# A ring of three split-weight chunks instead of four, and two more whole-chunk slots for raw weights

**Profiler page.** One profiled execution on the slowest core, in us unless ns is written; L12 is line 12 of the kernel. 1 busy time (PEld: TensorE's weight loads), 2 busy tenths in 40 slices (PEclk: granted clock), 3 DMA queues, 4 the chain that ended last, 5 costly groups with the idle time before them and its releaser, 6 DMA issues.

```text
span 714.5 us, 8981 instructions; the slowest of 8 cores (707.4 to 714.5 us)
## 1 busy us (share of the span) xinstructions
PE 666.9 (93%) x3290; PEld 427.0 (60%) x3290; DVE 553.9 (78%) x610; ACT 500.5 (70%) x615; POOL 31.9 (4%) x42
## 2 busy tenths in 40 slices
PE   3999979999999999999999999999999999898995
PEld 3998546688797455656656544555455554454553
DVE  4543677987798699989988877878787786877785
ACT  4567587877757878897777656766666666666574
POOL 0142700000000000000000000000000000000000
PEclk9999999999999999999999999999999999999999
DMA  8997459988899999999999999999999999999971
GB/s 239 308 309 221 134 161 282 306 272 277 264 280 281 335 322 319 332 338 332 344 333 335 337 333 335 337 340 340 333 334 337 339 338 339 339 339 333 341 261 41
DMA packets 39684, 214.69 MB, mean 300 GB/s; under 512 B 4899, under 2 KB 4916, under 8 KB 22218
## 3 DMA queue, kind: packets, MB, share of 16 engines
q1 hardware_dynamic: 37600, 206.11, 87.7%
q0 software_dynamic: 1888, 7.95, 4.0%
q10 hardware_dynamic: 152, 0.06, 0.1%
HBM read 212.93 MB, written 1.16 MB: 300 GB/s over the span
## 4 chain that ended last, share of the span: by engine, by line
PE 38%; DMA 38%; DVE 13%; ACT 7%; issue 3%; SPq 0%; ACTq 0%; DVEq 0%
DMA raw<-w_gu_in 21%; DMA raw<-w_down_in 15%; PE bank L432 12%; PE bank L433 11%; PE bank L434 11%; DVE w_lo L1510 10%; ACT w_hi L1076 4%; DMA raw<-w_in_in 1%; ACT L710 1%; PE bank L483 1%; ACT log_terms L710 1%; PE bank L484 1%; DVE early L1205 0%; PE bank L440 0%; PE bank L441 0%
## 5 line engine op out<-in xcount | busy, mean ns | idle before, releaser
L1510 DVE TENSOR_TENSOR w_lo<-raw,w_hi 128x1024 fp32r<-128x1024 f32 x119 | 143.7, 1229 | 54.8 <-ACT w_hi L1076 52.2
L1076 ACT CAST w_hi<-raw 128x1024 fp32r<-128x1024 f32 x119 | 121.4, 1047 | 56.7 <-DMA raw<-w_gu_in 14.7
L432 PE MATMUL bank<-w_hi,hn 128*68 128x512 f32 x352 | 140.9, 400 | 11.2 <-DVE w_lo L1510 10.1
L433 PE MATMUL bank<-w_hi,hn 128*68 128x512 f32 x352 | 138.4, 393 | 0.0
L434 PE MATMUL bank<-w_lo,hn 128*68 128x512 f32 x352 | 138.3, 393 | 0.0
L1510 DVE TENSOR_TENSOR w_lo<-raw_room,w_hi 128x1024 fp32r<-128x1024 f32 x94 | 111.9, 1221 | 31.0 <-ACT w_hi L1076 29.6
L1076 ACT CAST w_hi<-raw_room 128x1024 fp32r<-128x1024 f32 x94 | 95.6, 1049 | 36.6 <-DMA raw_room<-w_gu_in 13.4
L1510 DVE TENSOR_TENSOR w_lo<-raw_late,w_hi 128x1024 fp32r<-128x1024 f32 x81 | 96.8, 1222 | 24.0 <-ACT w_hi L1076 21.8
L1076 ACT CAST w_hi<-raw_late 128x1024 fp32r<-128x1024 f32 x81 | 83.0, 1048 | 37.8 <-DMA raw_late<-w_gu_in 16.9
L432 PEld LDWEIGHTS bank<-w_hi,hn 128*68 128x68 f32 x352 | 48.5, 138 | 61.5 <-DVE w_lo L1510 25.0
L432 PE MATMUL bank<-w_hi,hid_h 128*68 128x512 f32 x176 | 70.7, 401 | 8.7 <-DVE w_lo L1510 8.5
(11 more groups left out here) (239 smaller groups left out, 977.4 us busy)
## 6 DMA issues: line engine op xcount, KB each, us to landing
raw<-w_in_in SPq DMA_DIRECT2D x50, 512.0 KB, 7.9
raw_late<-w_gu_in SPq DMA_DIRECT2D x23, 1024.0 KB, 21.1
raw_room<-w_gu_in SPq DMA_DIRECT2D x23, 1024.0 KB, 21.4
raw<-w_gu_in SPq DMA_DIRECT2D x22, 1024.0 KB, 21.7
raw_room<-w_down_in SPq DMA_DIRECT2D x11, 1024.0 KB, 21.6
raw_late<-w_down_in SPq DMA_DIRECT2D x11, 1024.0 KB, 21.7
early<-w_gu_in SPq DMA_DIRECT2D x10, 1024.0 KB, 21.2
raw_partner<-w_gu_in SPq DMA_DIRECT2D x10, 1024.0 KB, 21.1
```

What stands on the lines that cost most here:

```text
L432: pe.matmul(out, op_h, mv_h, start=first, stop=False)
L433: pe.matmul(out, op_l, mv_h, start=False, stop=False)
L1076: nc.scalar.copy(w_hi[:, c % RING, :, :].rearrange("p k f -> p (k f)"), w[:, 0:CK * W])\
L1510: v.tensor_tensor(w_lo[:, c % RING, :, :].rearrange("p k f -> p (k f)"), w[:, 0:CK * W], f32(w_hi[:, c % RING, :, :].rearrange("p k f -> p ...
```

**Timings so far.**

| | before |
|---|---|
| median of 3 runs | 711.01 us (710.85 to 711.72) |
| profiled execution, its own time | 716.33 us |
| its span, slowest core | 714.5 us |
| PE busy | 666.9 us (93%) |
| DVE busy | 553.9 us (78%) |
| ACT busy | 500.5 us (70%) |
| moved by DMA | 214.69 MB, mean 300 GB/s |
| one cast of a chunk (ACT) | 1.05 us |
| one subtraction of a chunk (DVE) | 1.22 us |
| one matrix product of 512 columns, issue to end | 0.39 to 0.40 us |

**Computes.**

```python
proj = rmsnorm(x) @ w_in                      # q, k, v, r, a_lr, cb, cc, ch, cu, cv
loga = log_sigmoid(a_lr @ w_a2 + b_a) / 16    # decays of the gated linear attention
o_gla = gla(q, k, v, loga) * silu(r)          # 4 heads
o_conv = cb * short_conv(cc * ch)
o_cm = gelu(cu) * chunk_mlp(layernorm(gelu(cv)))
h = x + concat[o_gla, o_conv, o_cm] @ w_out
y = h + (silu(hn @ w_gate) * (hn @ w_up)) @ w_down      # hn = rmsnorm(h), d_ff = 5632
```

**Patch.** The ring of split weights holds three chunks instead of four, which takes away one chunk of `w_hi` and one of `w_lo`. In the memory two more raw slots of whole chunks are laid out (`raw_extra`), free from the start and used singly at first and as a ninth pair of the gate, up and down stage. They need two more semaphores; eight semaphores of small ScalarE steps are merged into three, with the waits on them recounted. The order of work on each engine, and the chunks that work hangs behind, stay as they are.

```diff
-RAW, RING = 5, 4
+RAW, RING = 5, 3
...
-SLOTS = LATE + ROOM
+SLOTS = LATE + ROOM + 2
...
-    free = [(i, None) for i in range(RAW)]
-    uses, slots = [0] * (RAW + len(comes)), []
+    free = [(i, None) for i in (*range(RAW), SLOTS - 2, SLOTS - 1)]
+    uses, slots = [0] * SLOTS, []
...
         raw = sb("raw", [P, RAW, CK * TX])
+        extra = sb("raw_extra", [P, 2, CK * TX])
         w_hi = sb("w_hi", [P, RING, CK, W], F32R)
         w_lo = sb("w_lo", [P, RING, CK, W], F32R)
...
+            if r - XCH >= PAIRED and slot >= SLOTS - 2:
+                at = (slot - SLOTS + 2) * CK * W
+                return extra[:].rearrange("p i f -> p (i f)")[:, at:at + CK * W], raw_in[SLOTS - 2], 16 * use
...
-            places += [late[:, i, :] for i in range(ROOM)]
+            places += [late[:, i, :] for i in range(ROOM)] + [extra[:, i, :] for i in range(2)]
...
+            if slot == SLOTS - 2:
+                return extra[:].rearrange("p i f -> p (i f)")[:, 0:2 * CK * W]
...
-                run(ex[:, (h + 1) % 2, :], bank[:, :], ACT.Exp, scale=1.0 / TAU).then_inc(s["ex_e"], 1)
-                run(qx[:, h, :], bank[:, TP - C:TP], ACT.Exp, scale=-1.0 / TAU).then_inc(s["exn_e"], 1)
-                act.wait_ge(s["ex_e"], h + 1)
-                act.wait_ge(s["exn_e"], h + 1)
+                run(ex[:, (h + 1) % 2, :], bank[:, :], ACT.Exp, scale=1.0 / TAU).then_inc(s["ex_long"], 1)
+                run(qx[:, h, :], bank[:, TP - C:TP], ACT.Exp, scale=-1.0 / TAU).then_inc(s["ex_long"], 1)
+                act.wait_ge(s["ex_long"], 2 * h + 2)
```

More of the change, by code:

```diff
@@ L133 @@
 EVENTS = """wal_hi wal_lo own_hi own_lo alr_out alr_done sum2 std_own rstd_own ss_tok std_tok rstd_tok q_tok gelu_cv ln_var
- ln_std vv_done z_pre z_abs z_exp z_ln loga_done ex_f kw_t ex_b exn_b kd_arg ex_kd kts_done ex_e exn_e k_scaled
+ ln_std vv_done z_pre z_terms z_ln loga_done ex_short kw_t kd_arg kts_done ex_long k_scaled
  qt_done at_done ats_done kdt_done kw_done ax_hi ax_lo xs_hi xs_lo v_done fin_done os_done sn_done cc_done z_done
@@ L788, in log_sigmoid_exp @@
                 act.wait_ge(s["z_pre"], n + 1)
-                run(lt[rows, tiles, :], loga[rows, tiles, :], ACT.Abs).then_inc(s["z_abs"], 1)
-                act.wait_ge(s["z_abs"], n + 1)
-                run(lt[rows, tiles, :], lt[rows, tiles, :], ACT.Exp, scale=-1.0).then_inc(s["z_exp"], 1)
+                run(lt[rows, tiles, :], loga[rows, tiles, :], ACT.Abs).then_inc(s["z_terms"], 1)
+                act.wait_ge(s["z_terms"], 2 * n + 1)
+                run(lt[rows, tiles, :], lt[rows, tiles, :], ACT.Exp, scale=-1.0).then_inc(s["z_terms"], 1)
             def log_sigmoid_ln(n):
                 rows, tiles = LOGA_PARTS[n]
-                act.wait_ge(s["z_exp"], n + 1)
+                act.wait_ge(s["z_terms"], 2 * n + 2)
                 run(lt[rows, tiles, :], lt[rows, tiles, :], ACT.Ln, bias=1.0).then_inc(s["z_ln"], 1)
@@ L822, in final_decay @@
                 bank, free, _ = ms("f")
-                run(ex[0:C, 0, :], bank[0:C, :], ACT.Exp, scale=1.0 / TAU).then_inc(s["ex_f"], 1)
-                act.wait_ge(s["ex_f"], 1)
+                run(ex[0:C, 0, :], bank[0:C, :], ACT.Exp, scale=1.0 / TAU).then_inc(s["ex_short"], 1)
+                act.wait_ge(s["ex_short"], 1)
                 act.nop().then_inc(free, 1)
@@ L830, in final_decay @@
                 act.wait_ge(s["kd_arg"], 1)
[L831 to L835, removed]
+                run(bS[:, 0], b, ACT.Exp).then_inc(s["ex_short"], 1)
+                run(bS[:, 1], b, ACT.Exp, scale=-1.0).then_inc(s["ex_short"], 1)
+                run(bS[:, 2], bS[:, 2], ACT.Exp).then_inc(s["ex_short"], 1)
+                act.wait_ge(s["ex_short"], 3)
                 act.nop().then_inc(free, 1)
@@ L1234, in final_keys @@
             def final_keys():
-                dve.wait_ge(s["ex_f"], 1)
+                dve.wait_ge(s["ex_short"], 1)
                 dve.wait_ge(s["loga_done"], 3)
@@ L1248, in sampled_keys @@
             def sampled_keys():
-                dve.wait_ge(s["exn_b"], 1)
-                dve.wait_ge(s["ex_kd"], 1)
+                dve.wait_ge(s["ex_short"], 4)
                 chain(v.tensor_tensor(bS[:, 3], kT[:, :, TP:TA], bS[:, 1], ALU.mult))
@@ L1254, in scale_keys @@
             def scale_keys(h):
-                dve.wait_ge(s["ex_e"], h + 1)
+                dve.wait_ge(s["ex_long"], 2 * h + 1)
                 if h == 0:
@@ L1261, in queries @@
                 dve.wait_ge(s["tp_done"], tp_n("qT"))
-                dve.wait_ge(s["exn_e"], HEADS)
-                dve.wait_ge(s["ex_b"], 1)
+                dve.wait_ge(s["ex_long"], 2 * HEADS)
+                dve.wait_ge(s["ex_short"], 2)
                 bank, free, _ = tp("qT")
```

**Effect.** The edit cost 7.0% of the run time.

The changed kernel takes 760.47 us (760.23 to 761.23) against 710.93 us: a ratio of 1.0702, 95% interval 1.0684 to 1.072, 49.5 us slower. The amount of work is the same. The span of the profiled execution grew by 44.3 us: TensorE's idle time by 27.4 us, and its busy time by 16.9 us, in part because it ran at a lower granted clock (mean 0.972 against 0.998).

The account below looks back on a forecast made before the run. The prediction took transfers to bound the end, from about 230 us. Its sum was 711.0 us, plus 8.3 for the shorter ring, minus 2.4 for the two slots: 717.0 us, with a range of 710.5 to 721.5.

Parts of the forecast that it names:

- The term that was mis-sized: Around chunk 11: the shorter ring puts the copy of alr 10.3 us late, 2 won back, 8.3 left.
- the step that was foreseen: After chunk 8 ends near 72.0 us: cast ends at 73.1, 7.2 us of ScalarE work puts alr at 80.3.
- The bound at the end: From about 230 us transfers bind at some 337 GB/s; the end moves with the work done by 220 us.
- The slots: Transfers two chunks ahead, 3.1 us; the shorter ring takes one back where TensorE sets the pace; 2.4 us saved counted.
- The other side: Before 137 us, idle ScalarE and VectorE time makes up the late alr copy: 708.0 us; chance of faster 0.12.

**Why the prediction was wrong.**

Predicted were 717.0 us, with a range of 710.5 to 721.5 and slower as the likeliest; measured are 760.47 us. The direction and the kind of cause were right, the size was off by a factor of eight, and two terms of the sum are to blame.

**The cause of the loss.** ScalarE and VectorE do their other work (squares, copies, activations, tiles) in one fixed order, behind given chunks of the weights, and a chunk is cast only when TensorE has used the one that lay in its place of the ring. A ring of three puts that wait one TensorE chunk later, and with it all the work behind. The ring at three alone gave a ratio of 1.0733, without slots and semaphores. Hanging all of this work one chunk earlier, with the ring still at three, brought the ratio from 1.0702 to 1.0166: 38 of the 49.5 us. Of the remaining 12 us the rows explain a part, by many short waits of TensorE for the low part of a chunk, which VectorE's subtraction writes (28 with 30.5 us in the first 400 us against 9 with 18.8 before): where a step of VectorE stands between cast and subtraction, a ring of three doesn't cover all three steps. No run takes these waits apart, so this last part is read, not shown.

**The term that was mis-sized.** The prediction looked at one place, around chunk 11, where ScalarE copies the low-rank product that TensorE needs, and put 10.3 us there, of which 2 were to be won back. Measured are 20.4 us by the end of chunk 9 (94.74 us against 74.38), the cast of chunk 16 is 23.8 us late, and nothing is won back. The 20.4 are four pieces, each rounded:
- The low-rank product starts at 65.27 us, not 59.90: 5.4 us. The prediction had 2 us, for chunk 10's cast alone. It missed that chunk 9's cast waits too (54.17 us, before 47.82) and has 7.3 us of squares behind it, so chunk 10 was cast at 62.39 us only.
- Low-rank product and chunk 8 take 12.8 us (65.27 to 78.08), before 10.1 (59.90 to 70.03): 2.7 us by the lower clock.
- TensorE waits 8.4 us for the copy, as ScalarE does its 7.2 us of work after chunk 8 and not beside it. This is the step that was foreseen, within 0.1 us of the 8.3 between chunk 8's end (72.0) and the copy (80.3).
- Gate products and chunk 9 take 8.3 us, before 4.5: 3.8 us, by the lower clock again.

**The term that was left out.** The prediction charged the ring once and gave no price to it for the rest of the kernel, although every piece of hung work has the same wait ahead of it. After chunk 16 the delay rose by 36 us more: 7.0 up to chunk 32, where the exponentials of the decays hang and the granted clock fell again (0.78 and 0.71 in the stretches from 110 to 130 us); 1.7 to chunk 38; 10.4 in the stretch of chunks 38 to 55; 5.9 up to the out blocks; 3.2 in them; 8.1 in the first 56 chunks of gate and up. The stretch from 38 to 55 can be read from two casts in a row. Before (idle before the cast and its releaser in brackets):

```profile
161.61 1.05 ACT L1076 CAST w_hi<-raw 128x1024 fp32r<-128x1024 f32 x1 [0.75 <-PE bank L434]
...
164.74 1.05 ACT L1076 CAST w_hi<-raw 128x1024 fp32r<-128x1024 f32 x1 [0.75 <-PE bank L434]
```

and after:

```profile
197.77 1.05 ACT L1080 CAST w_hi<-early 128x1024 fp32r<-128x1024 f32 x1 [1.46 <-PE bank L440]
...
201.35 1.05 ACT L1080 CAST w_hi<-early 128x1024 fp32r<-128x1024 f32 x1 [1.43 <-PE bank L440]
```

A chunk took 3.13 us, TensorE's own time, and takes 3.58 now. As read from the rows, from a chunk's end over cast, subtraction and two tile steps on each engine to the PSUM bank that TensorE needs for the chunk after next, the loop is longer than TensorE's work beside it. With the work hung one chunk earlier this stretch was back at the time of before.

**The bound at the end.** The prediction took transfers to set the pace from 230 us on, so that a delay before 220 us goes through in full and later ones cost nothing. But a share of 1.00 of the DMA engines only showed that transfers were under way: in the kernel before, the chain of waits runs through the engines, and between 360 and 388 us through TensorE alone, before it enters transfers at 390 us. After the change the casts' delay still grew from 48.8 us at chunk 88 (cast at 252.41 us before) to 60.1 at chunk 176, and TensorE was so far behind that it set the pace until 622 us. Transfers ran ahead of it then, and 17 of the 60 us came back by chunk 320. What stayed is what the transfers had lost: while TensorE stood still, casts and subtractions stopped and no raw slot came free, and over the first 400 us they ran at a mean of 245 GB/s instead of 288. These 17 MB take some 51 us at 337 GB/s, an estimate beside the measured 49.5.

**The slots.** 2.4 us saved were forecast. Ring alone and ring with slots differ by a ratio of 0.0031, some 2 us, with intervals that overlap; the size fits, but isn't resolved.

**The other side.** The prediction's strongest way to a faster kernel was that idle time of ScalarE and VectorE before 137 us makes up the delay of the copy. It did not: the casts were 23.8 us late at chunk 16 and 32.5 us at chunk 38 (138.73 us before).

**What to carry to other kernels.**

Where engines run in a fixed order, the depth of a ring is also the distance by which all other work on the producing engine runs ahead of the consumer. Shortening it by one moves every piece of that work one consumer chunk later, so list each wait that hangs behind the ring (which task follows the cast, who needs it, by when) before pricing it, and move the work along with the depth. Two raw slots on the far side of the producer don't stand in for a slot of the ring: here the kernels with and without them differ by some 2 us, not clear of the noise, against a loss of 49.5.

**What the chip showed that was not expected.**

TensorE's two gaps, 5.5 us ahead of the low-rank product and 8.4 us ahead of the products that read its copy, cost more than their length: the granted clock read 0.94 and 0.65 in the 5 us stretches of the gaps and 0.50 (1.2 GHz) in those behind, and the work after them took 2.7 and 3.8 us longer than before at 1.00, some 6.5 us on 13.9 us of waiting. The Trainium skill, "TensorE: Matmul & The Clock Gate", Part 1, says of the clock that "the default state is throttled, and activity releases the throttle". This trace agrees: 0.50 right after each gap, and 0.88 in the stretch from 70 to 75 us, when products had run on since 65.27 us.
